# A two-block transformer step on one core: half of each side product of the linear recurrence stands ahead of a level's last 64 matmuls

## The edit

The function that issues a side product gets a third argument, which half of it to issue: at level 0 the transposes of B or those of K, at levels 1 to 3 the heads of q = 0 and 1 or those of q = 2 and 3. The first half is called between the first products and the 64 others, the second half behind the others. The waits of a side product stand at the head of either half, so the first half carries them. The part behind the levels (n = LV - 1) is issued whole, as before. No other engine's program is touched, and the counts on the semaphores are the same.

```diff
--- before.py
+++ after.py
@@ -3190,8 +3190,8 @@
             def hv(buf_, h):
                 return buf_[:, h * 64:(h + 1) * 64]
 
-            def gram(banks, lhs, rh, sem):
-                for q in range(4):
+            def gram(banks, lhs, rh, sem, part):
+                for q in (2 * part, 2 * part + 1):
                     for hb in half:
                         for g in range(2):
                             h = 2 * q + g
@@ -3255,30 +3255,30 @@
                 if lat[s]:
                     output_rest(s)
 
-            def side(s, n):
+            def side(s, n, part):
                 A, R = At[s % 2], Rt[s % 2]
                 c = order[s] // RC
                 if n == 0:
-                    if s:
+                    if s and part == 0:
                         pe.wait_ge(sm["state_read"], s)
                         if lats[s]:
                             pe.wait_ge(sm["y_read"], lats[s])
-                    for i, b in enumerate((Bt, Kt)):
-                        for j in range(4):
-                            ins = nc.tensor.transpose(m[i][:, j * P:(j + 1) * P], b[:, j, :], ident)
-                    ins.then_inc(sm["turned"], 1)
+                    for j in range(4):
+                        ins = nc.tensor.transpose(m[part][:, j * P:(j + 1) * P], (Bt, Kt)[part][:, j, :], ident)
+                    if part == 1:
+                        ins.then_inc(sm["turned"], 1)
                 elif n == 1 and lat[s]:
                     pe.wait_ge(sm["rb_ready"], lats[s + 1])
                     pe.wait_ge(sm["rows_kept"], s + 1)
-                    gram(m, Bt, R, "gram_q")
+                    gram(m, Bt, R, "gram_q", part)
                 elif n == 2:
                     pe.wait_ge(sm["rows_kept"], s + 1)
                     if lat[s]:
                         pe.wait_ge(sm["qb_kept"], 2 * lats[s + 1])
-                    gram(m, Kt, A, "gram_m")
+                    gram(m, Kt, A, "gram_m", part)
                 elif n == 3 and lat[s]:
                     pe.wait_ge(sm["mt_kept"], 2 * s + 2)
-                    gram(m, Kt, R, "gram_k")
+                    gram(m, Kt, R, "gram_k", part)
                 elif n == LV - 1:
                     pe.wait_ge(sm["mt_kept"], 2 * s + 2)
                     if lat[s]:
@@ -3334,6 +3334,7 @@
                                 ins = mm(bp[g][hb, q * B:(q + 1) * B], Lm[g][(LC * s + n) % 2][o, q, :], Zb[g][o, q, :],
                                          start=True, stop=True, skip_group_check=True)
                         ins.then_inc(sm["prod_done"], 1)
+                    side(s, n, 0)
                     for g in range(2):
                         pe.wait_ge(sm["prod_kept"], i + g + 1)
                         if n:
@@ -3347,8 +3348,8 @@
                                 ins = mm(bz[g][o, cols], X[g][hb, q, :], Pm[g][hb, q, :], start=True, stop=True,
                                          skip_group_check=True)
                         ins.then_inc(sm["xz_done"], 1)
-                    side(s, n)
-                side(s, LV - 1)
+                    side(s, n, 1)
+                side(s, LV - 1, 1)
                 for g in range(2):
                     pe.wait_ge(sm["z_kept"], 2 * LC * s + 2 * LC - 2 + g + 1)
                     for q in range(4):
```

## The program it belongs to

```python
def wkv7_step(S, inp):
    r, w, k, v, a, b = inp
    sa = jnp.einsum('bhvk,bhk->bhv', S, a)
    S = S * w[:, :, None, :] + sa[..., None] * b[:, :, None, :] + v[..., None] * k[:, :, None, :]
    return S, jnp.einsum('bhvk,bhk->bhv', S, r)
...
    for d in range(2):
        S0 = jnp.zeros((B, RW_HEADS, RW_N, RW_N), jnp.float32)
        S_c, yc_d = direction(cx, d, S0)
        _, yl_d = direction(lat, d, S_c)
```

## Baseline

| | us |
|---|---|
| median of 3 runs | 4063.91 |
| lowest, highest | 4056.45, 4064.54 |
| the profiled execution's own time | 4064.46 |
| its span in the trace | 4062.6 |
| TensorE busy over the span | 3721.6 (92%) |
| stretch from 1607.5 to 1965.5, with both recurrence stages and the work between them | 358.0 |
| TensorE, VectorE, ScalarE, GpSimd busy in that stretch | 326.1, 246.2, 161.5, 174.3 |
| TensorE busy from 1680 to 1706 (one latent chunk) | 24.0 of 26 |

### Profiler output for the unedited kernel

One profiled execution on the slowest core, in us unless ns is written; L12 is line 12 of the kernel. 1 busy time (PEld: TensorE's weight loads), 2 busy tenths in 40 slices (PEclk: granted clock), 3 DMA queues, 4 the chain that ended last, 5 costly groups with the idle time before them and its releaser, 6 DMA issues. The chain is left out here.

```text
span 4062.6 us, 73333 instructions
## 1 busy us (share of the span) xinstructions
PE 3721.6 (92%) x31065; PEld 2587.4 (64%) x31065; DVE 1975.5 (49%) x3774; ACT 1153.5 (28%) x2381; POOL 636.5 (16%) x671
## 2 busy tenths in 40 slices
PE   5978888999989998989879999899999997999999
PEld 4844673444448783868643333597788876777877
DVE  4688751000035554767641212456577356646762
ACT  2124620000012414444311010226422224663221
POOL 0014400111102301525200000014000002430000
PEclk8989998999999998999989999999999998999999
DMA  5142238999953313010249999510233321012322
GB/s 175 43 160 87 79 155 328 392 395 395 394 193 114 113 38 130 4 44 4 98 176 421 422 421 421 214 43 22 75 94 98 94 85 44 22 48 74 97 89 83
DMA packets 192429, 648.39 MB, mean 160 GB/s; under 512 B 27324, under 2 KB 85692, under 8 KB 142040
## 3 DMA queue, kind: packets, MB, share of 16 engines
q1 hardware_dynamic: 182904, 617.75, 40.5%
q0 software_dynamic: 9200, 25.96, 2.3%
HBM read 621.55 MB, written 22.10 MB: 158 GB/s over the span
## 5 line engine op out<-in xcount | busy, mean ns | idle before, releaser
L4076 DVE TENSOR_TENSOR ffn_w_lo<-ffn_landing,ffn_w_hi 128x1024 fp32r<-128x1024 f32 x128 | 156.8, 1225 | 287.5 <-ACT ffn_w_hi L4054 287.5
L4025 PE MATMUL ffn_ps<-ffn_inT_hi,ffn_w_lo 128*128 128x512 f32 x704 | 276.7, 393 | 0.0
L4025 PE MATMUL ffn_ps<-ffn_inT_lo,ffn_w_hi 128*128 128x512 f32 x704 | 276.4, 393 | 0.0
L4025 PE MATMUL ffn_ps<-ffn_inT_hi,ffn_w_hi 128*128 128x512 f32 x704 | 274.1, 389 | 0.8 <-PEq L70 0.8
L4054 ACT ACTIVATE ffn_w_hi<-ffn_landing 128x1024 fp32r<-128x1024 f32 x128 | 134.3, 1050 | 176.7 <-PE ffn_ps L4038 163.7
L1593 ACT ACTIVATE probT<-probT_ps 128x384 f32<-128x384 f32 (+3 forms) x304 | 137.0, 462 | 94.0 <-PE probT_ps L1546 92.3
L4025 PEld LDWEIGHTS ffn_ps<-ffn_inT_hi,ffn_w_hi 128*128 128x128 f32 x704 | 133.6, 190 | 31.4 <-issue 2.4
L4025 PEld LDWEIGHTS ffn_ps<-ffn_inT_lo,ffn_w_hi 128*128 128x128 f32 x704 | 132.2, 188 | 28.9
L4025 PEld LDWEIGHTS ffn_ps<-ffn_inT_hi,ffn_w_lo 128*128 128x128 f32 x704 | 132.2, 188 | 27.4
L4038 PE MATMUL ffn_ps<-ffn_w_hi,hidden_hi 128*128 128x512 f32 x352 | 139.8, 397 | 7.1 <-DVE conv L4095 7.1
L1632 DVE TENSOR_REDUCE negmax<-score_ps 128x1 f32<-128x128 f32 (+4 forms) x240 | 130.3, 543 | 27.0 <-PE score_ps L1536 24.9
(11 more groups left out here) (835 smaller groups left out, 8520.9 us busy)
## 6 DMA issues: line engine op xcount, KB each, us to landing
w_quarter<-in_moe_w SPq DMA_DIRECT2D x384, 1024.0 KB, 16.9
ffn_landing<-in_f_w_up SPq DMA_DIRECT2D x88, 512.0 KB, 3.6
ada_ring<-in_ada_w SPq DMA_DIRECT2D x80, 512.0 KB, 5.7
ffn_landing<-in_f_w_down SPq DMA_DIRECT2D x44, 512.0 KB, 3.6
w_landing<-in_od_w_in SPq DMA_DIRECT2D x13, 1024.0 KB, 6.7
w_landing<-in_a_w_in SPq DMA_DIRECT2D x12, 1024.0 KB, 5.3
ada_landing<-in_ada_w SPq DMA_DIRECT2D x8, 1024.0 KB, 13.1
w_landing<-in_ev_w_in SPq DMA_DIRECT2D x6, 1024.0 KB, 5.2
```

Of the source, the lines that this page charges most:

```text
L4025: mm = nc.tensor.matmul(ps[c % 4][:, :], w[:, c % NP, cols], h[:, k, :], start=(k + i == 0), stop=(k == KD - 1 and i == 2))
L4076: nc.vector.tensor_tensor(wl[:, c % NP, :], land[:, c % NL, :], wh[:, c % NP, :].bitcast(F32), ALU.subtract).then_inc(split, 1)
```

## Forecast, written ahead of the run

The prediction took TensorE, issuing nearly without a break in the two recurrence stages (about 358 of 4062.6 us), as the bound. It summed -5 + 6 + 10 - 3 = +8 to +9 us, to 4073 us, between 4062 and 4085.

## On the chip

| | before | after |
|---|---|---|
| median of 10 runs each, us | 4061.51 | 4075.72 |
| lowest to highest, us | 4055.68 to 4067.98 | 4071.63 to 4083.54 |
| profiled execution's own time, us | 4064.46 | 4075.19 |
| its span, us | 4062.6 | 4073.4 |

What follows compares the result with a forecast made beforehand.

Steps and rivals of the forecast that it cites:

- The win for the copy of the first products: Recurrence levels: of 11.9 us in 41 TensorE waits for ScalarE's copy of the first products, 5 us would be won.
- the turned rows: Level 1: the moved half itself waits for rows ScalarE is still copying, which limits the win; no size given.
- Level 0, set at +6 us: Level 0, 6 chunks behind a latent one: the 64 others wait for VectorE's read of the former output, 1.0 us each.
- Levels 2 and 3, set at 16 stalls of 0.65 us: Latent chunks, levels 2 and 3: first half waits for VectorE's masks ahead of the 64 others, 10 us in 16 places.
- 3 us given back by the instruction stream: Level 2 side product: stalls just before can swallow part of TensorE's 0.81 us instruction pause; 3 us taken off.
- The rival theory: Experiments' rival R, split places: a half in front delays the others, VectorE's updates and next level whatever the banks hold; no chance given.

## Afterwards

### Why the prediction was right, and where its sum was off

The prediction said that the kernel would lose some 9 us, because the waits that a side product has at its head would now hold the 64 others as well, and put 4073 us between 4062 and 4085. The kernel took 4075.72 us beside 4061.51, ratio 1.0038 (1.0028 to 1.0047). The direction and the mechanism were right. That 4073 came within 3 us is partly luck: it was added up from 4063.91, the median of three runs before, and from the 4061.51 of ten runs the same sum gives about 4070. The loss itself was 14 us by the medians and 15.3 by the means, where 8 to 9 was forecast.

**Main cause.** The waits for VectorE, which reads the side banks, moved ahead of work that does not need those banks. TensorE's matmul queue stood idle in the recurrence for 27.3 us before and 40.7 after; 6.9 us of the new idle wait for the output addition at level 0 and 7.6 us for the masks at levels 2 and 3. With the same order of matmuls and only the output wait put at the half that writes the bank it guards, level 0 went back from 4.53 us to 3.34 in the six chunks and the kernel from 1.0038 to 1.0022 of before, 5.7 us (1.8 to 9.5) by the means over all runs. From there, with the masks cut short and the order kept, the kernel was at 1.0012 (4.7 us less, 1.6 to 7.9), and with levels 2 and 3 whole behind the others at 1.0011 (5.2 us less, 1.8 to 8.5). So for level 0 the wait is shown to be the cause by the level's own time. For the masks the two runs agree on the size, with wide intervals, and the trace names the wait.

**The win for the copy of the first products, set at 5 us: too large.** The wait for ScalarE's copy ahead of the others fell from 11.9 us to 3.1 in the view of one line. But that view adds the entries of TensorE's two queues, 7.9 us in 32 of the load queue and 4.0 us in 9 of the matmul queue, and a pause stands in both or is hidden by matmuls still running. The matmul queue's own idle for this copy fell from 5.0 us to 1.7 in the recurrence, 3.3 us. At level 1 the half in front itself waits 0.19 us for the turned rows in six chunks, 1.1 us together, as the prediction had named without a number. So 2 us were won in the place of 5.

**Level 0, set at +6 us: right, a little small.** The prediction took 1.0 us per chunk, from the start of the others to the end of the output addition in the trace of before. Measured were six stalls of up to 1.15 us, 6.9 us together. In a chunk read row by row, 0.14 us passed between the end of the addition and the first transpose. Level 0 went from 3.28 us to 4.53, 7.5 us in six chunks. With the stall gone and the half still in front it took 3.34 us, so the split by itself cost 0.06 us there.

**Levels 2 and 3, set at 16 stalls of 0.65 us, less 3 us given back by the instruction stream: the net of 7 us was right, its two parts only roughly.** Ten stalls were entered, 7.6 us, most of them 0.85 and 0.75 us where 0.4 to 0.9 was read. The instruction stream gave nothing back as less idle of its own (12.4 us before, 13.1 after). It gave back by taking the place of stalls: in five of the six places without one, TensorE had paused 0.47 to 1.38 us within the first products just ahead, and the mask was done or nearly so when the half product's turn came. With the masks cut short, the stalls for masks went from 9.0 to 1.7 us and the instruction gaps rose from 13.0 to 19.6, but that trace is of the longest run of its kernel (4070.74 us, median 4066.35), so it supports the trade and does not show its size.

The Trainium skill, Runtime: NRT & Kernel Launch, section Instruction fetch mechanics, says that each engine fetches its instructions ahead in blocks, of 256 instructions, and that the cost at a block's edge is mostly hidden. The traces agree on the 256: all 18 pauses before the change, all 21 after it and all 24 with the short masks stand at multiples of 256 of TensorE's own instructions from each other, to within one. Most edges indeed show no pause above 0.15 us, 61 of the 79 before the change, but the other 18 left TensorE idle for 12.4 us in 332.8 us of recurrence.

**The sum.** +6.9, +7.6, +1.1, -3.3 and +0.7 are 13.0 us of the 13.4 us of new idle, beside 14 us measured and 9 forecast. The forecast fell short by the oversized win, by the stalls of level 1 and by some 1 us each at level 0 and at levels 2 and 3.

**A premise that did not hold.** The prediction took it that the change adds no instruction. The matmuls are the same 31065, but the profile counts 73349 instructions after and 73333 before: both halves carry the waits. No run separates what these 16 cost.

**What stays open.** With levels 0 and 1 alone split and no stall for a mask or the output left, idle 27.5 us beside 27.3, the kernel still measured 0.11% over before, 4.5 us with an interval from 1 to 8, and with the short masks 0.12%. The rival theory, that a half in front makes the others late by itself, expected 0.15% or more in the first of these, which the interval still holds; its share of the whole loss can be no more than about this rest. The trace holds 2.4 us of the rest, as busy time. That a gram cut in two has to start and end twice (two halves of 0.67 us each where the whole took 1.05 to 1.15) is a weak candidate: with all 40 places split, TensorE's busy time in the two stages was 304.2 us beside 303.8 before. That the added waits and the moved halves shift the places where the 256-instruction pauses fall is another. Neither was measured by itself.

### What to carry to other kernels

When filler work is moved into a gap, its waits move with it: list what each piece of filler waits for, and compare the end of that wait with the start of the gap, before the gap's own length is counted as won. Cut filler along the resource that it waits for, so that the piece in front needs the wait that is over first; moving one wait from a half that did not need it gave back 5.7 of the 15.3 us (means over all runs) without moving a matmul. But look at what the cut does to the tiles: cut by bank, so that a half works on two of the four 64 x 64 tiles, the grams lost every mask stall and each half became 0.4 us longer (1.09 us for 0.67). And look where the profiled run stands among the runs of its kernel before a small rest is read from its trace: one trace here was of the shortest of twelve runs (4058.03 us, median 4064.65) and one of the longest of eleven (4070.74 us, median 4066.35).

### What the runs showed of the hardware

A stage can be full to the eye and still lose time to its instruction stream. The pauses marked "issue" came to 12.4 us before, 19.6 us once the stalls for masks were gone, and 3.3 us in the kernel whose half grams ran on two tiles of four. In that last kernel TensorE was busy 17.3 us longer in the same two stages than in the one with only the output wait moved, whose half grams ran on four (322.0 beside 304.7), and its pauses fell from 13.0 to 3.3 us. That fits a stream that keeps up where 256 instructions take longer by themselves; it rests on one trace of each kernel.

All 151 of these pauses above 0.15 us, in the eight traces, fall at one place in every 256 of TensorE's instructions, to within two. A pause of this kind can be told from others by counting.

The 16 records of half a gram, with four tiles in turn, took 0.67 us, and 1.09 us with two.
